# One sweep over x for all eight heads, with the sums of heads 4 to 7 kept in x's place, and scores on halves of the array

## Chip, cores and metric

The kernel runs on the 8 cores of one Trainium2 chip. Each core computes its own share and none waits for another; cores 0 to 3 form one die and 4 to 7 the other. The metric is the device time in microseconds of the slowest core.

## The reference

One decoder layer runs for 512 prompt tokens and for 8 sequences with one new token each (a "sample"), D = 2048, 8 heads of value width 128, 16 query and key heads of width 64, FFN width 5632. Shortened:

```python
xn = rmsnorm(h, g_mix); q, k, v, u = split(xn @ w_in)      # 4 x 1024
q, k = rope(q), rope(k)
w = softmax(q1 k1' * scale) - lam * softmax(q2 k2' * scale)  # causal; per head
o = rmsnorm(w @ v, g_sub) * (1 - lam_init)    # sample: 512 paged keys and values, and its own
pool_out = grouped_matmul(windowed_mean(u) - u, w_pool) * pool_scale
h = h + concat(o, pool_out) @ w_out
gate, up = split(rmsnorm(h, g_ffn) @ w_gate_up)
h = h + (silu(gate) * up) @ w_down
h = h + sigmoid(rmsnorm(h, g_ple) @ w_ple_gate) * (p @ w_ple_proj)
y = rmsnorm(h, g_final)                      # also returned: k, v, pooling state
```

## The kernel before, in words

**Split operands.** Everything is float32, and TensorE multiplies in a rounded format (fp32r). So every operand is split: ScalarE copies it rounded (`high_half`, L865 for weights), VectorE subtracts that copy from it (`low_part`, L386), and three matmuls make one product: high by high, high by low and low by high (L468 to L470 in `rows_chunk`, L486 in `tile`, L521 for the first two key tiles). Each core has 64 prompt rows of its own and two copies of its sample: R = 66 rows. Keys are computed for all T = 516 rows, u for 81 (with the 15 rows ahead of its own).

**The weight stream.** The weights come as 198 chunks of 1 MB (128 partitions by 2048 floats) in a fixed order (`STREAM`) on SP's DMA queue. They land in 16 raw slots, some of which hold x or pages at first; before SP issues a load it waits until VectorE has split what the slot held, or until the slot's other user is done (`FIRST_LOADS`, `NAT_READ`: the queue stands still in the meantime, as it is in order). The split halves have two buffers up to chunk 40 and three after (`SPLIT_SWITCH`). A chunk takes ScalarE two copies and VectorE two subtractions of 128 x 1024, and `rows_chunk` 12 matmuls of 512 columns.

**Order of the stages.** Chunks 0 to 31 follow `PLAN`: eight key tiles, between them four and four chunks for q and for u, then eight for the pooling half of w_out. Chunks 32 to 39 are the value weights (VP0 = 32), 40 to 47 the attention half of w_out (WA0), 48 to 135 gate and up (GU0), 136 to 179 down, 180 to 197 the per-layer input. Each engine's instructions are written out by hand in one order; `high_to(c)` and `low_to(c)` emit the splits of the chunks up to c at that place.

**Scores.** The query matrix of a pair of heads is zero-padded, so `scores(i)` (L590, L591) multiplies with all 128 rows of contraction, half of them zeros; it is plain float32, 512 columns each. ScalarE exponentiates, VectorE masks (L1346) and scales (L1356), `prob_turns` (L613) transposes the 64 by 512 probabilities, which are split into `wt_h` and `wt_l`. VectorE also multiplies the sample's query with its gathered key pages (L1322, L1324).

**Values.** Values aren't computed for all 512 rows. Instead the probabilities mix the rows of x, and the mix is projected: for each of 16 blocks dt of 128 channels, `turn_rows` transposes x high and low (8 transposes, L507, into banks 4 and 5), ScalarE and VectorE copy them back in place (L1013, L1426), `mix_rows` multiplies with the probabilities of four heads (12 matmuls of 256 columns, L649, banks 6 and 7), ScalarE and VectorE split the sum (L1026, L1431) into a double-buffered place beside the own rows, and `project_values` multiplies the value weights of the block with it (8 matmuls of 264 and 132 columns, L669, L670), adding over dt into banks 0 to 3, one per head. A first sweep of 16 steps does this for heads 0 to 3, a second one, without transposes, for heads 4 to 7; mixing runs one step ahead of projection. In the second sweep the sample's part is interleaved: `past_turns`, `new_scores`, softmax, `sample_turns`, `weigh` (L1450), `join_pages` (L1454), `sample_values` (L682).

**After the sweeps.** `take_sums`, `copy_low_sums` bring the sums out, `o_square`, `o_sums` (L690), `o_sqrt` (L1043), `o_norm` (L1470), `o_scale` (L1052) and `o_low` (L1477) norm and split them, for heads 0 to 3 at the end of the second sweep and for heads 4 to 7 after it. Then the eight chunks of w_out (two rows of four column quarters, banks `WO_BANKS`), the residual (`h_add`, L1553), its scaling, squares and splits (L1560, L1104, L1566), its transposes (`h_turns`, L507) and the FFN.

The code at the core of it:

```python
for w, x in ((xh3, wt_h), (xh3, wt_l), (xl3, wt_h)):          # mix_rows
    ins = nc.tensor.matmul(ps[:, 6 + g % 2, 0:4 * OWN], w[:, dt, at], x[:, 4 * s:4 * s + 4, n, :],
...
nc.tensor.matmul(ps[:, bank, :], q3[:, a, i % 2, :], kt[:, a, 0:SEQ], start=True, stop=False)   # scores
```

## Time and profile before

| what | value |
|---|---|
| median of 3 runs | 833.02 us (832.72 to 835.5) |
| the profiled execution | 830.51 us |
| its span, slowest core (3); all cores | 827.8 us; 819.0 to 827.8 |
| TensorE (PE), weight loads (PEld) | 776.1 us (94%), 539.9 us (65%) |
| VectorE (DVE), ScalarE (ACT), GpSimd (POOL) | 615.8 (74%), 497.7 (60%), 22.2 us (3%) |
| chain that ended last | PE 81%, DVE 12%, ACT 3%, DMA 2%, issue 1% |
| DMA | 221.79 MB, mean 268 GB/s |

Times are microseconds from the start of the span, unless marked ns; L12 is line 12 of the kernel. Busy time of an engine doesn't count branches and semaphores. The granted clock is the share of TensorE's full clock that the chip allowed in a stretch: 1.00 is 2.4 GHz, 0.50 is 1.2 GHz, and values between are means. Matmuls are pipelined and overlap, so the distance between their starts tells more than their own durations. A releaser (after "<-") is what ended an idle time.

### The profile page before, as it was taken

How to read it: one execution, taken by the hardware profiler on the slowest of the kernel's cores; microseconds unless marked ns; L12 is line 12 of the kernel's file. 1: busy time of each engine (PE TensorE's matmuls, PEld its weight loads, DVE VectorE, ACT ScalarE, POOL GpSimd, SP SyncE). 2: the span in 40 equal slices, each digit the busy share in tenths (PEclk: the TensorE clock that was granted, in tenths of full speed). 3: DMA queues.
4: the chain of work that ended last, by engine and by line, in shares of the span. 5: the costliest groups of instructions: out<-in, count | busy, mean ns of one | idle time of the engine just before them, and what ended most of it. 6: DMA issues, size and time to landing. Idle time of an engine off the chain costs nothing.

```text
span 827.8 us, 10479 instructions; the slowest of 8 cores (819.0 to 827.8 us)
## 1 busy us (share of the span) xinstructions
PE 776.1 (94%) x4005; PEld 539.9 (65%) x4005; DVE 615.8 (74%) x707; ACT 497.7 (60%) x601; POOL 22.2 (3%) x32
## 2 busy tenths in 40 slices
PE   4889999999899996879999999999999999999995
PEld 4867877777599996435555555555555555555553
DVE  3988587565665574678877888787888877978795
ACT  4865443444343442558776767776676776767874
POOL 1120000100000100000000000000000000000000
...
GB/s 255 318 222 299 185 124 150 225 122 315 214 96 103 150 163 271 287 260 247 339 347 341 338 337 346 344 341 331 340 346 340 340 339 343 338 338 336 340 221 26
DMA packets 35332, 221.79 MB, mean 268 GB/s; under 512 B 3790, under 2 KB 4060, under 8 KB 10448
## 3 DMA queue, kind: packets, MB, share of 16 engines
...
## 4 chain that ended last, share of the span: by engine, by line
PE 81%; DVE 12%; ACT 3%; DMA 2%; issue 1%; SPq 0%; ACTq 0%; DVEq 0%
PE banks L468 20%; PE banks L469 19%; PE banks L470 19%; PE banks L486 7%; DVE w_low L386 5%; PE banks L649 5%; PE banks L507 3%; PE banks L669 2%; PE banks L521 2%; DMA raw<-in_x_t 2%; ACT w_high L865 1%; PE banks L670 1%; PE banks L591 1%; PE banks L590 1%; PE banks L613 1%
## 5 line engine op out<-in xcount | busy, mean ns | idle before, releaser
L468 PE MATMUL banks<-w_high,activations 128*66 128x512 f32 x592 | 246.2, 416 | 0.0
L469 PE MATMUL banks<-w_low,activations 128*66 128x512 f32 x592 | 245.4, 415 | 0.0
L470 PE MATMUL banks<-w_high,activations 128*66 128x512 f32 x592 | 245.4, 415 | 0.0
L386 DVE TENSOR_TENSOR w_low<-raw,w_high 128x1024 fp32r<-128x1024 f32 x146 | 173.2, 1219 | 28.6 <-ACT w_high L865 27.7
L865 ACT ACTIVATE w_high<-raw 128x1024 fp32r<-128x1024 f32 x146 | 148.7, 1052 | 48.3 <-PE banks L470 15.6
L470 PEld LDWEIGHTS banks<-w_high,activations 128*66 128x66 f32 x592 | 86.7, 146 | 60.2 <-issue 0.6
L468 PEld LDWEIGHTS banks<-w_high,activations 128*66 128x66 f32 x592 | 86.7, 146 | 59.0 <-issue 1.3
L469 PEld LDWEIGHTS banks<-w_low,activations 128*66 128x66 f32 x592 | 86.9, 147 | 58.2 <-issue 0.4
L386 DVE TENSOR_TENSOR w_low<-raw_late,w_high 128x1024 fp32r<-128x1024 f32 x52 | 61.7, 1220 | 13.8 <-ACT w_high L865 13.8
L386 DVE TENSOR_TENSOR w_low<-raw_probs,w_high 128x1024 fp32r<-128x1024 f32 x52 | 61.4, 1219 | 9.9 <-ACT w_high L865 9.9
L386 DVE TENSOR_TENSOR w_low<-keys,w_high 128x1024 fp32r<-128x1024 f32 x48 | 56.1, 1218 | 5.4 <-ACT w_high L865 5.3
L865 ACT ACTIVATE w_high<-raw_late 128x1024 fp32r<-128x1024 f32 x52 | 53.4, 1053 | 9.2 <-PE banks L470 9.2
L865 ACT ACTIVATE w_high<-raw_probs 128x1024 fp32r<-128x1024 f32 x52 | 52.8, 1051 | 8.9 <-PE banks L470 8.9
L865 ACT ACTIVATE w_high<-keys 128x1024 fp32r<-128x1024 f32 x48 | 49.5, 1056 | 14.5 <-PE banks L470 14.5
L468 PE MATMUL banks<-w_high,own_split 128*66 128x512 f32 (+1 forms) x96 | 41.0, 427 | 12.6 <-DVE w_low L386 6.3
L386 DVE TENSOR_TENSOR w_low<-qu_rows,w_high 128x1024 fp32r<-128x1024 f32 x34 | 40.8, 1220 | 5.3 <-ACT w_high L865 5.1
L865 ACT ACTIVATE w_high<-qu_rows 128x1024 fp32r<-128x1024 f32 x34 | 35.2, 1054 | 15.2 <-PE banks L486 7.6
L1026 ACT ACTIVATE own_split<-banks 128x256 fp32r<-128x256 f32 x32 | 12.3, 386 | 52.8 <-PE banks L649 52.7
L486 PE MATMUL banks<-x_high,w_high 128*128 128x258 f32 x192 | 42.1, 301 | 1.0 <-DVE w_low L386 1.0
L386 DVE TENSOR_TENSOR w_low<-wide,w_high 128x1024 fp32r<-128x1024 f32 x32 | 38.3, 1221 | 6.4 <-ACT w_high L865 6.3
L470 PE MATMUL banks<-w_high,own_split 128*66 128x512 f32 (+1 forms) x96 | 39.6, 412 | 0.0
L469 PE MATMUL banks<-w_low,own_split 128*66 128x512 f32 (+1 forms) x96 | 39.5, 412 | 0.0
...
## 6 DMA issues: line engine op xcount, KB each, us to landing
...
wide<-in_weights SPq DMA_DIRECT2D x16, 1024.0 KB, 13.5
...
```

The lines of the kernel that those rows point to most:

```text
L386: eng.tensor_tensor(wls[s][:, q], raws[raw_slot(RAW_OF["w", c])][:, q], whs[s][:, q].bitcast(F32), ALU.subtract).then_inc(S["w_low"], 1)
L468: nc.tensor.matmul(out, hi, wh, start=first, stop=False)
L469: nc.tensor.matmul(out, hi, wl, start=False, stop=False)
L470: return nc.tensor.matmul(out, lo, wh, start=False, stop=last)
L486: ins = nc.tensor.matmul(ps[:, b + a, 0:HT], w, x[:, k, a * HT:(a + 1) * HT], start=k == 0 and w is wh and x is xh3, stop=k == KD - 1 and ...
L507: return nc.tensor.transpose(out, in_, ident[0:n, 0:n])
L521: ins = nc.tensor.matmul(ps[:, 2 * t + a, 0:HT], w, x[:, k, a * HT:(a + 1) * HT], start=k == 0 and w is wh and x is xh3, stop=k == KD - 1 ...
L590: nc.tensor.matmul(ps[:, bank, :], q3[:, a, i % 2, :], kt[:, a, 0:SEQ], start=True, stop=False)
L649: ins = nc.tensor.matmul(ps[:, 6 + g % 2, 0:4 * OWN], w[:, dt, at], x[:, 4 * s:4 * s + 4, n, :], start=n == 0 and w is xh3 and x is wt_h, ...
L669: nc.tensor.matmul(ps[:, i, 0:4 * R], whs[slot][:, at], both_moving(dt, g, i), start=dt == 0, stop=False)
L865: nc.scalar.activation(whs[split_slot(c)][:, q], raws[raw_slot(r)][:, q], ACT.Copy).then_inc(S["w_high"], 1)
L1026: nc.scalar.activation(mixed_part(g, 0), mixed_sum(g), ACT.Copy).then_inc(S["xw_high"], 1)
```

## The change

- One sweep over x mixes all eight heads: `mix_rows` has 12 matmuls of 512 columns. The sums of heads 0 to 3 go beside the own rows as before, those of heads 4 to 7 are split and written into x's high rows of the same block, whose last reader is that mix (`kept_part`).
- The second sweep only projects: 16 matmuls of 132, 132, 66 and 66 columns per block, since own and kept rows lie apart.
- `scores(p)` takes a pair of heads at once: each head's half, 64 rows of contraction, goes to its own half of the array and its own bank (6, 7).
- The sample's scores, softmax, page weights and sums stand in the pooling output stage and the first sweep; `sample_values` has 56 columns instead of 2 and stands between the sweeps.
- The pooling output alternates between banks 4 and 3; key tile 7 comes after its second chunk, not its fourth; prob_turns 4 to 7 all stand in that stage.
- At the start chunk 1 goes ahead of x piece 2 and the constants' DMA some loads later; sums of squares stand behind weight splits; `x_stats` follows q chunk 2, and a small square root loads the table ahead.
- 20 raw slots instead of 16 (two new ones from chunk 66 on), others free earlier (as in `FIRST_LOADS`, `TURNED_READ`, `MIXED_READ`), and the third split buffer comes at chunk 37. `SPLIT_SWITCH` was 40.
- The norm of heads 0 to 3 stands under the second sweep; each `h_turns` comes one chunk later. The activations of the FFN are stored interleaved.

The diff, cut to its core:

```diff
-+ [("key", 6)] + [("wo", i) for i in range(4)] + [("key", 7)] + [("wo", i) for i in range(4, 8)])
++ [("key", 6)] + [("wo", 0), ("wo", 1), ("key", 7)] + [("wo", i) for i in range(2, 8)])
+SAMPLE_MIX = 4
+WO_OUT = (4, 3, 4, 3)
+SV = 56
-STREAM = [("x", 0), ("w", 0), ("x", 1), ("x", 2), ("w", 1), ("x", 3)] + [("w", c) for c in range(2, CHUNKS)]
+STREAM = [("x", 0), ("w", 0), ("x", 1), ("w", 1), ("x", 2), ("x", 3)] + [("w", c) for c in range(2, CHUNKS)]
-RAW_ALL = 16
-BEGIN_SLOTS = (0, 1, 2, 7, 14, 8, 15)
-FIRST_LOADS = {28: 9, 29: 14, VP0 + 5: 10, VP0 + 13: 11, VP0 + 15: 12, VP0 + 17: 13, VP0 + 18: 3, VP0 + 20: 4,
-               VP0 + 21: 5, VP0 + 22: 6, VP0 + 26: 7, VP0 + 27: 8}
-LAST_LOADS = {10: DN0 + 30, 11: GU0 + 6, 12: GU0 + 6, 13: GU0 + 6}
-NAT_READ = {11: 4, 12: 8, 13: 12, 3: 12, 4: 16, 5: 16, 6: 16}
+RAW_ALL = 20
+BEGIN_SLOTS = (0, 1, 2, 14, 18, 19, 15)
+FIRST_LOADS = {28: 9, 29: 14, VP0 + 5: 10, VP0 + 8: 3, VP0 + 10: 7, VP0 + 11: 8, VP0 + 12: 4, VP0 + 15: 5, VP0 + 16: 6,
+               VP0 + 18: 11, VP0 + 20: 12, VP0 + 22: 13, VP0 + 34: 16, VP0 + 35: 17}
+LAST_LOADS = {10: DN0 + 30, 11: GU0 + 9, 12: GU0 + 33, 13: GU0 + 65}
+TURNED_READ = {3: 4, 4: 8, 5: KD, 6: KD}
+MIXED_READ = {11: VP0 + 4, 12: VP0 + 5, 13: VP0 + 6}
+ACT_SLOTS = {0: 11, 3: 12, 7: 13}
-SPLIT_SWITCH = WA0
+SPLIT_SWITCH = VP0 + 5
 def split_slot(c):
-    return c % 2 if c < SPLIT_SWITCH else (2, 0, 1)[(c - SPLIT_SWITCH) % 3]
+    return c % 2 if c < SPLIT_SWITCH else (2, 1, 0)[(c - SPLIT_SWITCH) % 3]
...
+elif r == 6:
     sync.dma_start(C[:, :], const).then_inc(S["consts"], 16)
 slot, before = raw_slot(r), RAW_BEFORE[r]
 if kind == "w" and c in FIRST_LOADS and slot in (7, 8):
-    sync.wait_ge(S["osample_ready"], 1)
+    sync.wait_ge(S["v_weighed"], 7)
+elif slot in (16, 17) and before is None:
+    chunk_used(sync, GU0 - 1)
-elif slot in NAT_READ:
-    sync.wait_ge(S["xw_ready"], KD + NAT_READ[slot])
+elif slot in TURNED_READ:
+    sync.wait_ge(S["xw_ready"], TURNED_READ[slot])
+elif slot in MIXED_READ:
+    chunk_used(sync, MIXED_READ[slot])
-def scores(i):
-    bank = 6 + i % 2
-    pe.wait_ge(S["rotated"], i // 2 + 1)
+def scores(p):
+    pe.wait_ge(S["rotated"], p + 1)
     pe.wait_ge(S["q_spread"], 4)
-    if i < 2:
+    if p == 0:
         pe.wait_ge(S["tile_freed"], 3)
     else:
-        pe.wait_ge(S["top_ready"], i - 1)
-    a = i // 2 * 2
-    nc.tensor.matmul(ps[:, bank, :], q3[:, a, i % 2, :], kt[:, a, 0:SEQ], start=True, stop=False)
-    nc.tensor.matmul(ps[:, bank, :], q3[:, a + 1, i % 2, :], kt[:, a + 1, 0:SEQ], start=False,
-                     stop=True).then_inc(S["scores"], 1)
+        pe.wait_ge(S["top_ready"], 2 * p)
+    for a in (2 * p, 2 * p + 1):
+        for half in range(2):
+            rows_ = slice(half * P // 2, (half + 1) * P // 2)
+            ins = nc.tensor.matmul(ps[:, 6 + half, :], q3[rows_, a, half, :], kt[rows_, a, 0:SEQ],
+                                   start=a == 2 * p, stop=a == 2 * p + 1)
+            if a % 2:
+                ins.then_inc(S["scores"], 1)
...
+def turn_rows(dt):
     for bank, x in ((4, xh3), (5, xl3)):
+        if dt:
+            pe.wait_ge(S[("nat_high", "nat_low")[bank - 4]], dt)
+        elif bank == 4:
+            pe.wait_ge(S["h_pooled"], 3)
+        else:
+            pe.wait_ge(S["prob_low"], NH)
+        if dt == SAMPLE_MIX + 3 and bank == 5:
+            pe.wait_ge(S["sample_paired"], 2)
+if dt >= 2:
+    pe.wait_ge(S["xw_low"], 2 * (dt - 1))
 at = slice(n * P, (n + 1) * P)
 for w, x in ((xh3, wt_h), (xh3, wt_l), (xl3, wt_h)):
-    ins = nc.tensor.matmul(ps[:, 6 + g % 2, 0:4 * OWN], w[:, dt, at], x[:, 4 * s:4 * s + 4, n, :],
+    ins = nc.tensor.matmul(ps[:, 6 + dt % 2, :], w[:, dt, at], x[:, :, n, :],
-    pe.wait_ge(S["top_ready"], NH)
-    pe.wait_ge(S["dups_zeroed"], 1)
-elif dt == 0:
+    pe.wait_ge(S["h_pooled"], 4)
+    pe.wait_ge(S["new_scored"], 1)
+elif g == KD:
     pe.wait_ge(S["acc_freed"], 1)
-pe.wait_ge(S["xw_low"], g + 1)
+    pe.wait_ge(S["xw_low"], 2 * KD)
+if g < KD:
+    pe.wait_ge(S["xw_low"], 2 * g + 1)
 for i in range(4):
     if j == 0 and i % 2 == 0:
         low_wait(pe, c, i // 2)
     at = slice(i * Q4 + j * P, i * Q4 + (j + 1) * P)
-    nc.tensor.matmul(ps[:, i, 0:4 * R], whs[slot][:, at], both_moving(dt, g, i), start=dt == 0, stop=False)
-    ins = nc.tensor.matmul(ps[:, i, 0:4 * R].rearrange("p (a l n) -> p a l n", a=2, l=2)[:, :, 0, :],
-                           wls[slot][:, at], high_moving(dt, g, i), start=False, stop=dt == KD - 1)
+    wh, wl = whs[slot][:, at], wls[slot][:, at]
+    if g < KD:
+        nc.tensor.matmul(ps[:, i, 0:4 * R], wh, both_moving(dt, i), start=dt == 0, stop=False)
+        ins = nc.tensor.matmul(ps[:, i, 0:4 * R].rearrange("p (a l n) -> p a l n", a=2, l=2)[:, :, 0, :],
+                               wl, high_moving(dt, i), start=False, stop=dt == KD - 1)
+    else:
+        nc.tensor.matmul(ps[:, i, 0:2 * R], wh, own_moving(dt, 2), start=dt == 0, stop=False)
+        nc.tensor.matmul(ps[:, i, 2 * R:4 * R], wh, kept_moving(dt, i, 2), start=False, stop=False)
+        nc.tensor.matmul(ps[:, i, 0:R], wl, own_moving(dt, 1), start=False, stop=False)
+        ins = nc.tensor.matmul(ps[:, i, 2 * R:3 * R], wl, kept_moving(dt, i, 1), start=False,
+                               stop=dt == KD - 1)
-nc.tensor.matmul(ps[:, 4, 2 * i:2 * i + 2], val_pages[:, 0, i * P:(i + 1) * P], ones[:, 0:2],
+nc.tensor.matmul(ps[:, 4, i * SV:(i + 1) * SV], val_pages[:, 0, i * P:(i + 1) * P], ones[:, 0:SV],
...
-if i == 0:
+if i == 2:
     x_stats()
-tile(4, {4: lambda: scores(0), 5: lambda: scores(1)})
+tile(4, {5: lambda: scores(0)})
-tile(5, {4: lambda: scores(2), 5: lambda: scores(3)})
-tile(6, {3: pooling, 5: lambda: scores(4), 6: lambda: scores(5), 9: pool_out})
+tile(6, {3: pooling, 6: lambda: scores(2), 9: pool_out})
 for i in range(8):
-    if i == 4:
-        tile(7, {})
+    if i == 2:
+        tile(7, {5: lambda: prob_turns(5)})
     pool_out_chunk(i)
-    if i in (1, 3):
-        prob_turns(4 + i // 2)
-    elif i == 5:
-        scores(6)
-        scores(7)
+    if i == 1:
+        prob_turns(4)
+    elif i == 2:
+        past_turns()
+    elif i == 3:
+        scores(3)
+        new_scores()
+    elif i in (5, 6):
+        prob_turns(i + 1)
 turn_rows(0)
 turn_rows(1)
 mix_rows(0)
 turn_rows(2)
 mix_rows(1)
 project_values(0)
-for g in range(1, DT):
-    if g + 2 < KD:
-        turn_rows(g + 2)
-    elif g == KD - 2:
-        prob_turns(6)
-        prob_turns(7)
-    if g + 1 < DT:
-        mix_rows(g + 1)
-    if g == KD:
-        past_turns()
-        new_scores()
-    elif g == KD + 4:
+for dt in range(1, KD):
+    if dt + 2 < KD:
+        turn_rows(dt + 2)
+    if dt + 1 < KD:
+        mix_rows(dt + 1)
+    if dt == SAMPLE_MIX:
         sample_turns()
+    project_values(dt)
+sample_values()
+for g in range(KD, DT):
     project_values(g)
-    if g == KD + 12:
-        sample_values()
-    elif g == KD + 14:
+    if g == KD + 6:
         o_sums(0)
-if i == 0 and n == 1:
+if i == 0 and n == 0:
     o_sums(1)
-if i == 1 and n:
-    h_turns(n - 1)
+if i == 1 and n >= 2:
+    h_turns(n - 2)
-if j == 0 and i == 0:
-    h_turns(3)
+if j == 0 and i < 2:
+    h_turns(2 + i)
-act.wait_ge(S["xw_ready"], KD + 8)
+act.wait_ge(S["xw_ready"], KD)
...
+high_to(26)
 prob_high(5)
-high_to(30)
+high_to(29)
 exp(6)
 exp(7)
+high_to(30)
+prob_high(6)
+high_to(31)
+prob_high(7)
 high_to(VP0)
+nc.scalar.activation(mixed_part(dt, 0), by_head(mixed_sum(dt, 0)), ACT.Copy).then_inc(S["xw_high"], 1)
+nc.scalar.activation(kept_part(dt, 0), mixed_sum(dt, 1), ACT.Copy).then_inc(S["xw_high"], 1)
-    elif g == KD + 2:
+    if g == 2:
         act.wait_ge(S["new_scored"], 2)
         nc.scalar.activation(se, se, ACT.Exp, scale=SCALE, bias=top_s,
                              accum_out=sum_s).then_inc(S["exp_sample"], 1)
     if g % 4 in (1, 2):
-        high_to(value_chunk(g) + 1 + g // 28, g % 4)
-    elif g == 27:
-        high_to(WA0)
-    if g == KD + 13:
-        o_square(0)
-    elif g == KD + 14:
-        o_sqrt(0)
+        high_to(value_chunk(g) + 1, g % 4)
+copy_low_sums(0)
+high_to(VP0 + 5)
+o_square(0)
+high_to(VP0 + 6)
+o_sqrt(0)
+high_to(VP0 + 7)
 o_scale(0)
+high_to(WA0 + 1)
 copy_low_sums(1)
 o_square(1)
-high_to(WA0 + 2)
+high_to(WA0 + 2, 1)
 o_sqrt(1)
-for n in range(4):
-    high_to(WA0 + 6 + n)
-    h_square(n)
-    h_high(n)
-high_to(GU0 + 3)
+for t in range(7):
+    high_to(WA0 + 6 + t, 1)
+    if t >= 3:
+        h_high(t - 3)
+    high_to(WA0 + 6 + t)
+    if 1 <= t < 5:
+        h_square(t - 1)
...
 x_low(1)
+low_to(1)
+x_low(2)
 sum_squares(0)
-x_low(2)
-low_to(1)
+x_low(3)
+low_to(2)
 sum_squares(1)
-x_low(3)
+low_to(3)
 sum_squares(2)
+low_to(4, 1)
 sum_squares(3)
 dve.wait_ge(S["sq_summed"], PIECES)
 nc.vector.tensor_copy(total_own[:, 0:R], total[:, OWN0:OWN0 + R]).then_inc(S["x_summed"], 1)
 nc.vector.tensor_copy(total_own[:, R:UR], total[:, OWN0 - HALO:OWN0]).then_inc(S["x_summed"], 1)
-low_to(3)
-low_to(4)
+low_to(6)
 for n in range(2):
     W.step(nc.vector.reciprocal(rstd[:, n * HT:(n + 1) * HT], rstd[:, n * HT:(n + 1) * HT]))
-    low_to(5 + n)
...
 low_to(25)
+prob_low(4)
+low_to(26)
 add_pooled(0)
-prob_low(4)
+prob_low(5)
 low_to(27)
+rotate(7)
+low_to(28)
+take_past()
+low_to(29)
 add_pooled(1)
-prob_low(5)
-low_to(28)
-rotate(7)
-low_to(30)
-add_pooled(2)
 mask_scores(6)
 mask_scores(7)
+scale_probs(6)
+scale_probs(7)
+dve.wait_ge(S["new_ready"], 1)
+nc.vector.tensor_copy(se[:, SEQ:SEQ + 1], ps[0:16, 2, 0:1]).then_inc(S["new_scored"], 1)
+low_to(30)
+prob_low(6)
+low_to(31)
+add_pooled(2)
+prob_low(7)
 low_to(VP0)
 add_pooled(3)
-nc.vector.memset(xo[:, :, KD * XR:].rearrange("p l (h n) -> p l h n", h=8)[:, :, :, OWN:R].bitcast(F32),
-                 0.0).then_inc(S["dups_zeroed"], 1)
+def xw_low(dt):
+    dve.wait_ge(S["xw_high"], 2 * dt + 2)
+    tt(mixed_part(dt, 1), by_head(mixed_sum(dt, 0)), mixed_part(dt, 0).bitcast(F32), ALU.subtract).then_inc(S["xw_low"], 1)
+    tt(kept_part(dt, 1), mixed_sum(dt, 1), kept_part(dt, 0).bitcast(F32), ALU.subtract).then_inc(S["xw_low"], 1)
-for g in range(1, DT):
+for g in range(1, KD):
     if g + 2 < KD:
         nat_low(g + 2)
-    elif g == KD - 2:
-        prob_low(6)
-        prob_low(7)
-    if g + 1 < DT:
+    if g + 1 < KD:
         xw_low(g + 1)
-    if g == KD:
-        take_sums(0)
+    if g == SAMPLE_MIX:
+        take_pairs()
     if g % 4 in (1, 2):
-        low_to(value_chunk(g) + 1 + g // 28, g % 4)
-    elif g == 27:
-        low_to(WA0)
-    if g == 3:
-        scale_probs(6)
-    elif g == 4:
-        scale_probs(7)
-    elif g == KD:
-        take_past()
-        dve.wait_ge(S["new_ready"], 1)
-        nc.vector.tensor_copy(se[:, SEQ:SEQ + 1], ps[0:16, 5, 0:1]).then_inc(S["new_scored"], 1)
-    elif g == KD + 1:
+        low_to(value_chunk(g) + 1, g % 4)
+    if g == 1:
         dve.wait_ge(S["past_copied"], 1)
         dve.wait_ge(S["new_scored"], 1)
         W.step(nc.vector.tensor_reduce(top_s, se, AX.X, ALU.max))
         W.wait()
         ts(top_s, top_s, -SCALE, None, ALU.mult).then_inc(S["new_scored"], 1)
-    elif g == KD + 3:
+    elif g == 3:
         dve.wait_ge(S["exp_sample"], 1)
         W.step(nc.vector.reciprocal(coef_s, sum_s))
         W.wait()
         W.step(tt(coef_s, coef_s, sign_s, ALU.mult))
         W.wait()
         ts(se, se, coef_s, None, ALU.mult).then_inc(S["sample_scaled"], 1)
-    elif g == KD + 5:
-        dve.wait_ge(S["sample_turned"], 1)
-        p3 = ps[:, 5, 0:64].rearrange("p (n h c) -> p n h c", n=NPG, c=2)
-        q2_ = ps[0:4, 5, 64:80].rearrange("p (h c) -> p h c", c=2)
-        W.step(nc.vector.tensor_copy(ws, p3[:, :, :, 0]))
-        W.step(nc.vector.tensor_copy(ws_new, q2_[:, :, 0]))
-        W.wait()
-        tt(ws, ws, p3[:, :, :, 1], ALU.add).then_inc(S["sample_paired"], 1)
-        tt(ws_new, ws_new, q2_[:, :, 1], ALU.add).then_inc(S["sample_paired"], 1)
-    elif KD + 6 <= g < KD + 10:
-        weigh(g - KD - 6)
-    elif g == KD + 10:
-        join_pages(0, 1, 2)
-    elif g == KD + 11:
+    elif g in (SAMPLE_MIX + 1, SAMPLE_MIX + 2):
+        for n in range(2):
+            weigh(2 * (g - SAMPLE_MIX - 1) + n)
+    elif g == SAMPLE_MIX + 3:
+        join_pages(0, 1, 4)
         join_pages(2, 3, 4)
-    elif g == KD + 12:
+    elif g == SAMPLE_MIX + 4:
         join_pages(0, 2, 6)
-    elif g == KD + 13:
-        o_sample(0)
+take_sums(0)
+low_to(VP0 + 5)
+o_sample(0)
+low_to(VP0 + 6)
 o_norm(0)
+low_to(VP0 + 7)
+o_low(0)
+low_to(WA0 + 1)
 take_sums(1)
-o_low(0)
 o_sample(1)
 low_to(WA0 + 2)
 o_norm(1)
-for n in range(4):
-    low_to(WA0 + 6 + n)
-    h_add(n, WO_BANKS[n], WA0 + 5 + n)
-    h_scale(n)
-    h_low(n)
-low_to(GU0 + 3)
+for t in range(7):
+    if t >= 3:
+        h_scale(t - 3)
+    low_to(WA0 + 6 + t, 1)
+    if t >= 3:
+        h_low(t - 3)
+    if 1 <= t < 5:
+        h_add(t - 1, WO_BANKS[t - 1], WA0 + 4 + t)
+    low_to(WA0 + 6 + t)
```

## Rows read from the trace of the kernel before

**Rows 1.** The two dies: median span of their cores, mean granted TensorE clock

```profile
die 0 (median of its cores): 826.4 us, clock 0.919
...
die 1 (median of its cores): 821.9 us, clock 0.956
```

**Rows 2.** Windows: start:end us, busy of PE, PEld, DVE, ACT, POOL, clock, DMA share, GB/s

```profile
57.50:112.00 54.50, 53.84 (x358) 45.39 (x359) 40.06 (x67) 21.92 (x30) 2.06 (x3) 0.95 0.67 216
...
177.70:220.80 43.10, 39.50 (x217) 27.62 (x215) 29.35 (x35) 19.54 (x23) 1.29 (x2) 1.00 0.70 224
...
220.80:272.00 51.20, 50.33 (x439) 50.12 (x440) 27.43 (x45) 22.49 (x40) 0.00 (x0) 1.00 0.36 123
...
272.00:310.70 38.70, 37.03 (x324) 36.42 (x323) 24.93 (x45) 15.72 (x28) 4.79 (x5) 1.00 0.52 168
...
314.50:318.60 4.10, 4.04 (x19) 4.00 (x19) 0.00 (x0) 0.00 (x0) 0.00 (x0) 0.50 0.99 304
...
333.30:337.30 4.00, 4.00 (x10) 2.26 (x11) 2.53 (x5) 2.32 (x3) 0.55 (x1) 0.50 1.09 289
...
371.00:800.00 429.00, 429.00 (x1770) 254.72 (x1769) 355.26 (x332) 309.47 (x335) 0.57 (x1) 0.89 0.98 334
...
170.00:173.20 3.20, 3.20 (x31) 3.20 (x31) 2.26 (x8) 0.93 (x4) 0.00 (x0) 1.00 0.84 271
```

**Rows 3.** Waits on core 4 from 600 to 815 us: total, times, longest

```profile
ACT w_high L865 <- DMA wide<-in_weights: 5.2, 3, 3.4
```

**Rows 4.** Chain of waits, first sweep: start us, us, what

```profile
231.62 0.88 PE banks L507 x8
...
232.51 1.42 PE banks L649 x12
...
234.84 0.88 PE banks L507 x8
```

**Rows 5.** TensorE's timeline from 310 us; in brackets, idle before and its releaser

```profile
314.56 3.57 PE L682 MATMUL banks<-const_sb,keys 128*128 128x2 f32 x16 [3.62 <-DVE keys L1454]
...
333.29 0.69 PE L468 MATMUL banks<-w_high,own_split 128*66 128x512 f32 x1 [6.08 <-DVE own_split L1477]
```

**Rows 6.** Waits from 220.8 to 371 us: total, times, longest

```profile
PE banks L507 <- DVE products L1553: 5.5, 4, 2.1
```

**Rows 7.** TensorE's timeline at the start

```profile
28.76 0.42 PE L521 MATMUL banks<-x_high,w_high 128*128 128x258 f32 x1 [2.39 <-DVE w_low L386]
...
50.18 0.39 PE L470 MATMUL banks<-w_high,x_low 128*66 128x512 f32 x1
...
51.57 0.40 PE L470 MATMUL banks<-w_high,x_low 128*66 128x512 f32 x1
...
53.55 0.44 PE L468 MATMUL banks<-w_high,x_high 128*66 128x512 f32 x1 [0.90 <-DVE w_low L386]
...
57.53 0.36 PE L486 MATMUL banks<-x_high,w_high 128*128 128x258 f32 x1 [0.99 <-DVE w_low L386]
```

**Rows 8.** Chain of waits, pieces with a count

```profile
100.37 0.86 PE banks L590 x2
...
117.93 0.84 PE banks L613 x8
...
169.76 3.52 PE banks L568 x32
```

**Rows 9.** TensorE's timeline, wait for a weight split of the u stage

```profile
146.30 0.71 PE L468 MATMUL banks<-w_high,own_split 128*81 128x512 f32 x1 [2.26 <-DVE w_low L386]
```

**Rows 10.** Groups by form: busy us, mean ns of one, idle before, releaser

```profile
L386 DVE TENSOR_TENSOR w_low<-raw,w_high 128x1024 fp32r<-128x1024 f32 x146 | 173.2, 1219 | 28.6 <-ACT w_high L865 27.7
...
L1431 DVE TENSOR_TENSOR own_split<-banks,own_split 128x256 fp32r<-128x256 f32 x32 | 13.5, 423 | 30.8 <-ACT own_split L1026 30.8
...
L1426 DVE CAST x_low<-banks 128x512 fp32r<-128x512 f32 x16 | 11.0, 687 | 7.1 <-PE banks L507 7.1
...
L1470 DVE RECIPROCAL wide<-wide 128x264 f32<-128x264 f32 x2 | 3.6, 1802 | 5.1 <-ACT wide L1043 5.1
```

185 lines of the change are left out of this document (94 added, 91 removed).

## Prediction

> **What bounds the kernel now.** I read the cores first [rows 1]: the slowest core and its die end at 826 to 828 us, the other die at 822 us with a higher granted clock. Then the busy time by stretch [rows 2]. From 371 us to the end the FFN runs with TensorE busy all the time at a clock of 0.89, VectorE at 355 of 429 us and the DMA engines at 0.98. On the slow die the matmuls end last there. On the other, ScalarE waits for weights that have not landed: the largest group after 600 us, for one slot, has 5.2 us in three waits [rows 3]. So the FFN has two limits close together, and whatever is gained ahead of it moves the end only if its first matmul comes earlier and the weights do too.
>
> Ahead of the FFN I read the chain of waits and TensorE's timeline. One step of the first sweep over x is 8 transposes (0.88), 12 matmuls of 256 columns (1.42) and the value projection, which fills the rest: transposes start at 231.62 and 234.84, so a step takes 3.22 us and the 8 projection matmuls 0.92, 0.114 each [rows 4]. These steps have no stalls. Afterwards they do: 3.62 us before the sample's value matmuls, 6.08 before the output projection [rows 5], and 5.5 us in four waits of the h transposes [rows 6]. The clock follows: 0.50 from 314.5 to 318.6 and from 333.3 to 337.3 [rows 2].
>
> **Part by part.** One profiled execution, 830.51 us, with a span of 827.8 on its slowest core, carries the sum; it is 2.5 us under the median of 833.02, so I subtract the sum from the median.
>
> *Start.* w1 goes ahead of x2, the constants later, and w_low of chunk 1 no longer stands behind sums of squares. TensorE's wait of 2.39 us at 28.76 [rows 7] goes mostly; x2 lands a transfer later, which takes about 1 back: -1.5, and -1 for a stretch run at a lower clock after that wait (0.50 after other waits [rows 2]). The two reciprocals, between weight splits now, follow them: waits of 0.90 and 0.99 go [rows 7]: -2.
>
> *Scores on halves.* A pair of heads takes 8 instructions of 512 columns at 0.43 (two are 0.86) [rows 8], 3.44 us, beside two switches of the matmul order. After, 8 instructions use half of the rows each. Bounds: 3.44 if they run one after another, 1.72 if two at a time; a switch fewer saves 0.4 either way. But in the u stages it is VectorE that ends last: TensorE waits 2.26 us for w_low at 146.30 [rows 9], behind masks, page products and scaling, which start when both heads of a pair are done. Serial halves make that chain 0.8 later twice, side by side 1.1 earlier twice; in the other two pairs TensorE itself keeps 0.4 or 2.1. Ends: +0.8 and -6.4. No row is nearer to one, so the middle: -3. The Trainium skill, TensorEngine Tiling (Array Packing), Key Properties and Performance Considerations, says that a contraction of up to 64 rows can run as two tiles in parallel, and that a change of tiling mode drains the engine; by it the sum would be 3 us better, less the drains; no run here shows it yet.
>
> *Pooling output stage, 177.7 to 220.8.* prob_turns 6 and 7, past_turns and new_scores come in (about 2.4 us: 8 small matmuls are 0.84 [rows 8]); two alternating banks remove waits for add_pooled, TensorE being busy only 39.5 of 43.1 us [rows 2]. I keep 1.5 of the 3.6 us idle for new waits: net 0. SP, POOL: the page gather on POOL's queue is issued before the sweep instead of in its second half, as new_scores comes before it; VectorE uses it from step 5, 20 us later. The constants' transfer is moved past two weight and two x transfers on SP's queue; its first reader is x_stats, later too.
>
> *First sweep.* Per step: 8 transposes 0.88, 12 matmuls of 512 columns, 8 of the projection 0.92. Such matmuls start 0.23 apart in a stretch without waits (six of them from 50.18 to 51.57) [rows 7]: 2.76. The step is 4.56, sixteen are 73, and with 2 us of stalls, at its start and there, 75. VectorE has per step x_low 0.69, two sum splits of 0.42 and in every second one a w_low of 1.22 [rows 10]; in steps 5 and 6 two page products of w_low's size come on top, 5.2 in all, which the one step that the mixing runs ahead absorbs but for 1 us. The mixing saves only 0.1 us a step: columns count, and they are the same.
>
> *Second sweep.* No mixing, but 16 projection matmuls in a step in place of 8, of 132 and 66 columns. Bounds: 66 columns after a load of 128 take 0.110 (3.52 for 32) [rows 8], the present projection 0.114. A matmul this short costs its weight load, whatever its columns. 256 times 0.11: 28. If the clock is half, the same load-bound kind takes 0.223 (3.57 for 16) [rows 5]. I take 0.11. Sample values before it: 16 at 0.11, 1.8, which also hides take_sums(0).
>
> Together 75 + 28 + 1.8 and 1 for waits, 106, against 112.5 now (220.76 to 333.29): -6.5. The wait for o_low goes because heads 0 to 3 are normed under the second sweep; next late is o_low(1), about 13 us after that sweep by its copies, root, reciprocal and two weight splits in between, against 11 us of four chunks.
>
> *Output projection to the second FFN chunk, 333.29 to 370.9, 37.6 us.* Nine chunks of 12 matmuls at 0.23 and transposes are 27. h_turns one chunk later takes the four waits (5.5) away, no idle keeps the clock up, a third split buffer comes earlier. VectorE then ends last: eight chunks of 2.44 are 19.5; four steps of an add (0.69) and two operations of 264 columns (0.42) 6; sums and norm of heads 4 to 7, a reciprocal of 1.80 and some six of 0.42 [rows 10], 4.5: 30 in all. -7.6.
>
> *Supply.* Slots for weights come sooner: two new ones, pages' slots after v_weighed rather than osample_ready, x's after 4, 8 and 16 steps of the one sweep. Chunk 55 now waits for the split of chunk 42, in the output projection (chunks 40 to 47); after, for that of 40, ahead of it, and the projection itself starts 15 us earlier: 25 us sooner, more than TensorE gains. In the FFN a slot comes round after 14 chunks, not 12. The DMA engines, at 0.36 and 0.52 in the two sweep stretches [rows 2], have the room. If that cover is gone the price is the supply rival below. The FFN's own instructions are unchanged: 0.
>
> Sum: -2.5 -2 -3 +0 -6.5 -7.6 = -21.6, rounded with the early exp, table load and x_stats moves (-1) to -23. Forecast 810 us, own range 802 to 818.
>
> **Rivals.** *The clock falls in the second sweep* (ends slower). For: TensorE then only runs short matmuls behind loads for 28 us; the nearest in kind, at 314.5, stood at 0.50 throughout, after an idle, and dense matmuls from 333.3 on began at 0.50 too [rows 2]. Against: 31 of 66 columns from 170.0 to 173.2 kept 1.00 [rows 2]. But that one lasts a ninth of the new stretch, and is plain float32, in which 512 columns cost 0.43 against 0.23 [rows 7, 8], so that its 66 columns stream for longer than the new ones'. Price: 256 x (0.223 - 0.11) = 29, less 5 for those before the fall, plus 3 for the output projection's start: 27, time 837. It decides if more than 22 us is lost. The Trainium skill, TensorE: Matmul & The Clock Gate, Part 1, has the clock of 2.4 GHz granted only to a recently busy engine, 1.2 GHz otherwise; by that rule this is the outcome; in the rows at 0.50 the trace agrees.
>
> *VectorE keeps what TensorE gains*: it is at 29 to 40 of each 43 to 54 us in front, and the end of the output projection hangs on it. Front gain 2, projection gain 4: 821.
>
> *Halves not side by side*: the change doesn't do what it says there. +3.8: 814.
>
> *Weights late*: if the slots gain nothing, the fast die's cores are starved after 600 us and the end comes only some 8 us earlier: 825. Against: slot counts.
>
> **Numbers.** Chances: forecast 0.48, clock 0.27, VectorE 0.12, halves 0.08, weights 0.05. The point is the forecast's. The range 802 to 839 leaves out the tails. About 0.3%, 2.5 us, is what a measurement of this kernel can tell from no change. Faster: all but the clock case, 0.73, and its lower part 0.04; same 0.06; slower 0.17.
>
> **What would show it.** Second sweep 28 us at a clock of 1.00 with matmuls 0.11 apart, or over 50 at 0.50. A sweep step 4.56. Two L-numbers of scores with starts a few ns apart, a pair in 1.7. No idle over 1 us before the output projection, h transposes without waits. FFN's first gate chunk at about 345. Core 4's waits for DMA after 600 gone. It would be wrong if 512-column mixing draws the clock below 1.00, if steps take over 5 us, or if the FFN's rate falls on the slow die as the other is no longer starved.

## The result and the profile after

The changed kernel takes 839.09 us (median of 5; 835.81 to 839.72) where the kernel before takes 833.02 in the same comparison: a ratio of 1.0062, 95% interval 1.0036 to 1.0087. It is slower by 0.6%, just outside my range (802 to 839) and 29 us from the 810 that I took. The profiled execution took 835.81 us; its slowest core, 4, has a span of 834.0.

The chain that ended last and the two dies of the changed kernel:

```profile
PE 60%; DMA 25%; DVE 9%; ACT 3%; issue 2%; SPq 1%; ACTq 0%; DVEq 0%
```

```profile
die 0 (median of its cores): 828.6 us, clock 0.956
die 1 (median of its cores): 829.2 us, clock 0.957
```

DMA was 2% of that chain and is 25%. Before, the other cores of the slowest one's die had 2 to 3% and those of the other die 13 to 17%; now all eight have 21 to 25%, so late weights are part of the chain on every core and not on one die only. The windows of core 4 (columns as in [rows 2]) are the pooling output stage, the first sweep, the end of the second sweep, the output projection with the first FFN work, and two stretches of the FFN:

```profile
185.00:229.00 44.00, 42.70 (x260) 31.03 (x259) 31.00 (x43) 20.08 (x25) 8.79 (x6) 0.96 0.74 239
229.00:302.00 73.00, 72.12 (x436) 62.52 (x435) 41.04 (x71) 26.00 (x55) 0.00 (x0) 1.00 0.45 161
...
312.00:359.00 47.00, 47.00 (x221) 46.79 (x220) 10.94 (x11) 8.06 (x9) 0.00 (x0) 0.50 0.61 221
359.20:387.00 27.80, 24.83 (x108) 14.69 (x109) 23.73 (x30) 18.97 (x25) 0.80 (x1) 0.95 0.66 201
387.00:600.00 213.00, 211.71 (x948) 125.99 (x948) 186.69 (x179) 163.76 (x179) 0.00 (x0) 1.00 0.98 331
600.00:800.00 200.00, 188.68 (x817) 109.38 (x816) 162.36 (x154) 140.21 (x152) 0.57 (x1) 0.99 1.00 336
```

The third row is the result in one line: 47 us with TensorE busy all the time, at half its clock. Its timeline there, one head of one block:

```profile
330.19 0.46 PE L708 MATMUL banks<-own_split,w_high 128*128 128x132 f32 x1
330.45 0.42 PE L709 MATMUL banks<-x_high,w_high 128*128 128x132 f32 x1
330.66 0.36 PE L710 MATMUL banks<-own_split,w_low 128*128 128x66 f32 x1
330.83 0.40 PE L711 MATMUL banks<-x_high,w_low 128*128 128x66 f32 x1
331.05 0.46 PE L708 MATMUL banks<-own_split,w_high 128*128 128x132 f32 x1
```

The four matmuls start 0.86 us after the four before them, 0.215 each, the distance that [rows 5] gave for loads at half clock. The first sweep is as forecast: in the chain of waits transposes begin at 234.68 and 239.18, 4.5 us apart, and hold 0.87 of it, the mixing 2.73. Over the whole sweep a step is 4.57 (73.1 us for sixteen).

```profile
234.68 0.87 PE banks L537 x8
235.55 2.73 PE banks L680 x12
...
239.18 0.88 PE banks L537 x8
```

Where the time went, as means over the 8 cores of one profile each, in us; the landing is worked out from the bytes that the trace shows on SP's queue. The last three columns are from the chips of the experiments (e6 and e9 ran on one, e16 on another), on each of which the kernel before takes 822 to 824 in the median; one experiment (e9) is shown ahead of its turn:

```
stretch                                   before  changed | before  changed  e9
start to first scores                       99.7    107.3 |   99.0    105.4   99.8
first scores to first mix                  123.4    118.8 |  122.4    118.5  117.8
first mix to output projection             109.8    127.0 |  109.7    127.6  106.2
output projection to first FFN matmul       32.3     27.8 |   32.2     28.1   27.0
first FFN matmul to the end                458.9    447.4 |  453.6    442.1  443.2
end of span                                824.1    828.2 |  816.9    821.7  794.0
weights of chunk 64 landed                 387.3    389.8 |  385.3    389.1  361.7
```

Two stretches are worse than before: the start (+6 to +8) and the sweeps (+17 to +18). In some of the runs below pairs of neighbouring cores, or a whole die, stood at a clock of 0.81 in the front stages; "undisturbed" are the other cores, and the runs in which no core did.

### The profile page after: what moved, and what is told of

It is laid out like the page before. It is cut to its first block, busy times and chain, and to the rows that moved or that the text cites. A ratio compares the mean times of both kernels' runs of the same rounds, so it can differ in the third digit from the quotient of the medians.

```text
span 834.0 us, 10298 instructions; the slowest of 8 cores (821.9 to 834.0 us)
## 1 busy us (share of the span) xinstructions
PE 775.5 (93%) x3941; PEld 541.0 (65%) x3941; DVE 610.7 (73%) x706; ACT 493.3 (59%) x602; POOL 25.8 (3%) x32
## 4 chain that ended last, share of the span: by engine, by line
PE 60%; DMA 25%; DVE 9%; ACT 3%; issue 2%; SPq 1%; ACTq 0%; DVEq 0%
PE banks L498 12%; PE banks L499 11%; PE banks L500 11%; PE banks L516 8%; DMA raw<-in_weights 6%; PE banks L680 5%; DVE w_low L395 5%; DMA raw_own<-in_weights 5%; DMA raw_probs<-in_weights 4%; DMA raw_late<-in_weights 4%; DMA qu_rows<-in_weights 4%; DMA products<-in_weights 3%; PE banks L708 2%; PE banks L537 2%; ACT w_high L908 2%
## 5 line engine op out<-in xcount | busy, mean ns | idle before, releaser
L498 PE MATMUL banks<-w_high,activations 128*66 128x512 f32 x592 | 234.4, 396 | 13.4 <-DVE w_low L395 9.7
L500 PE MATMUL banks<-w_high,activations 128*66 128x512 f32 x592 | 232.6, 393 | 0.0
L499 PE MATMUL banks<-w_low,activations 128*66 128x512 f32 x592 | 232.5, 393 | 0.0
L395 DVE TENSOR_TENSOR w_low<-raw,w_high 128x1024 fp32r<-128x1024 f32 x130 | 153.1, 1219 | 36.6 <-ACT w_high L908 35.7
L908 ACT ACTIVATE w_high<-raw 128x1024 fp32r<-128x1024 f32 x130 | 132.0, 1052 | 47.7 <-PE banks L516 24.3
L498 PEld LDWEIGHTS banks<-w_high,activations 128*66 128x66 f32 x592 | 80.7, 136 | 72.9 <-DVE w_low L395 9.0
L500 PEld LDWEIGHTS banks<-w_high,activations 128*66 128x66 f32 x592 | 80.7, 136 | 56.4 <-issue 0.2
L395 DVE TENSOR_TENSOR w_low<-raw_own,w_high 128x1024 fp32r<-128x1024 f32 x84 | 98.5, 1219 | 15.9 <-ACT w_high L908 15.8
L908 ACT ACTIVATE w_high<-raw_own 128x1024 fp32r<-128x1024 f32 x84 | 85.5, 1053 | 18.9 <-DMA raw_own<-in_weights 10.3
L395 DVE TENSOR_TENSOR w_low<-raw_probs,w_high 128x1024 fp32r<-128x1024 f32 x44 | 51.6, 1219 | 8.6 <-ACT w_high L908 8.3
L516 PE MATMUL banks<-x_low,w_high 128*128 128x258 f32 x192 | 39.2, 286 | 0.0
L516 PE MATMUL banks<-x_high,w_low 128*128 128x258 f32 x192 | 39.2, 286 | 0.0
## 6 DMA issues: line engine op xcount, KB each, us to landing
queries<-in_weights SPq DMA_DIRECT2D x10, 1024.0 KB, 22.8
```

The costliest lines, as they stand in the source:

```text
L395: eng.tensor_tensor(wls[s][:, q], raws[raw_slot(RAW_OF["w", c])][:, q], whs[s][:, q].bitcast(F32), ALU.subtract).then_inc(S["w_low"], 1)
L498: nc.tensor.matmul(out, hi, wh, start=first, stop=False)
L499: nc.tensor.matmul(out, hi, wl, start=False, stop=False)
L500: return nc.tensor.matmul(out, lo, wh, start=False, stop=last)
L516: ins = nc.tensor.matmul(ps[:, b + a, 0:HT], w, x[:, k, a * HT:(a + 1) * HT], start=k == 0 and w is wh and x is xh3, stop=k == KD - 1 and ...
L908: nc.scalar.activation(whs[split_slot(c)][:, q], raws[raw_slot(r)][:, q], ACT.Copy).then_inc(S["w_high"], 1)
```

## The experiments

### The second sweep

**e2.** Each matmul of the second sweep streams its columns twice, the second time into unused columns of the same bank (block 0 alone keeps one of its four plain). Loads and results are otherwise as in the change. The first of the four, shortened:

```diff
-nc.tensor.matmul(ps[:, i, 0:2 * R], wh, own_moving(dt, 2), start=dt == 0, stop=False)
+nc.tensor.matmul(twice(i, 0, 2, 4 * R), wh, own_twice(dt, 2), start=dt == 0, stop=False)
...
+def own_twice(dt, parts): return bass.AP(xo, dt * XR, [[2 * XO, P], [0, 2], [XO, parts], [1, R]])
+def twice(i, at, parts, apart): return bass.AP(ps, i * Q4 + at, [[8 * Q4, P], [apart, 2], [R, parts], [1, R]])
```

> The changed kernel, where each matmul of the second sweep streams its columns twice, the second time into unused columns of the same bank: 264, 264, 132 and 132 columns instead of 132, 132, 66 and 66, with as many instructions and weight loads. Theory (the clock falls because the matmuls stream few columns between loads): the granted clock stays at 1.00 in the second sweep, which takes 28 to 31 us instead of 54, and as every slot for weights then comes free 24 us sooner the kernel takes 812 to 818. Rival (the clock falls for another reason, such as plain length of a stretch that is bound by loads): clock 0.50, sweep 54 to 57, 839 or more. Second rival (the clock stays, but the weights' stream is bound by something else): sweep 30, total over 830.

Measured: 806.42 us, ratio to before 0.9812 (0.9784 to 0.9840); the clock stays at 1.00 and the stretch from the sample's values to the last projection takes 32.9 us instead of 53.7. That stretch on core 4:

```profile
303.30:336.20 32.90, 32.90 (x277) 32.75 (x277) 16.45 (x21) 12.91 (x15) 0.81 (x1) 1.00 0.91 297
```

The same results with more columns take 21 us less there. The theory holds, though the sweep is 2 us longer than it said, and the total 6 us below its range.

**e5.** The same with the start as before (e4, below).

> Both: columns streamed twice in the second sweep, and the start as before. If the two losses are separate and add up: 804 to 810, with the FFN's first chunk at about 344 on core 4. If the stream of weights has a limit of its own (3.1 us a chunk from chunk 64 on): over 815 and waits for weights on all cores from 500 us on.

Measured: 803.82, ratio 0.9753 (0.9725 to 0.9781), undisturbed cores of the profiled run ending at 792.7 to 801.2. Both gains are there, the total at the lower edge of the first case, but ScalarE waits for weights near the end, as the second case has it.

**e9.** Only the high weights' matmuls twice, on the start as before; with e5 this is the fastest form. The diff leaves out block 0, whose second matmul stays plain.

```diff
-nc.tensor.matmul(ps[:, i, 0:2 * R], wh, own_moving(dt, 2), start=dt == 0, stop=False)
-nc.tensor.matmul(ps[:, i, 2 * R:4 * R], wh, kept_moving(dt, i, 2), start=False, stop=False)
+nc.tensor.matmul(twice(i, 0, 2, 4 * R), wh, own_twice(dt, 2), start=dt == 0, stop=False)
+nc.tensor.matmul(twice(i, 2 * R, 2, 2 * R), wh, kept_twice(dt, i, 2), start=False, stop=False)
```

> The start as before, and in the second sweep only the matmuls of the high weights stream twice: 264, 264, 66 and 66 columns a head and block, 660 in all against 396 in the change, 528 in the run with the low ones doubled and 792 with all. If the clock follows the columns in all: it stays at 1.00 if it does with 528, and may with 660; the sweep then takes 30 to 31 us and the kernel 800 to 805. If it falls: sweep 54, 830 to 833.

Measured: 799.36 and 800.77 in the undisturbed runs, ratio 0.9774 (0.9711 to 0.9837) over all that were compared. The windows of core 3, columns as above, are the sweep with the sample's values and two stretches of the FFN:

```profile
288.20:321.20 33.00, 33.00 (x278) 32.85 (x276) 16.43 (x21) 12.93 (x15) 0.81 (x1) 1.00 0.94 282
349.00:600.00 251.00, 251.00 (x1117) 149.29 (x1116) 220.39 (x210) 193.66 (x211) 0.00 (x0) 0.99 1.00 340
600.00:790.00 190.00, 173.70 (x752) 100.62 (x749) 153.09 (x151) 131.53 (x150) 0.57 (x1) 0.98 0.91 310
```

**e7.** Only the low weights' matmuls twice, so that all four have 132 columns, on the start as before (block 0 has one plain low matmul more per head instead).

> The start as before, and in the second sweep only the matmuls of the low weights stream their columns twice: four of 132 columns a head and block instead of 132, 132, 66 and 66; none of them takes longer than its weight load at full clock. If the 66-column matmuls alone draw the clock down: it stays at 1.00, the sweep takes 28 to 29 us and the kernel 800 to 803. If it is the columns in all that count and 528 for 16 loads of four heads are still too few: clock 0.50, sweep 54, 830 to 833.

Measured: neither case, but both. Some cores keep the clock through the sweep and some lose it, others in each run. Windows of core 0 and then of core 3 in one execution, from the sample's values to the last projection:

```profile
291.00:322.30 31.30, 31.30 (x279) 31.15 (x278) 16.11 (x21) 12.78 (x15) 0.82 (x1) 1.00 0.90 257
```

```profile
291.00:346.50 55.50, 55.50 (x280) 55.21 (x280) 16.29 (x21) 12.98 (x15) 0.81 (x1) 0.55 0.68 211
```

The same instructions on both: 31.3 us at 1.00, 55.5 at 0.55. As the slowest core counts, nine of ten runs took 815.95 or more and one 799.16.

**e13.** Blocks 0 to 7 as in e9, blocks 8 to 15 as in the change (the pair of forms under `if dt < 8`).

> The start as before; blocks 0 to 7 of the second sweep stream the high weights' matmuls twice, blocks 8 to 15 are as in the change. Theory (the clock follows the columns that TensorE streams): it stays at 1.00 in the first half of the sweep, 16.5 us, falls to 0.50 a few us after block 8 begins, and the second half takes 22 to 26 us; the total is 808 to 812. Rival (once the clock has held through the beginning, it holds): second half 14.3 us, total 798 to 800.

Measured: core 0 runs its first plain block from 308.15, and the clock falls 5 us later; windows of it:

```profile
289.00:306.50 17.50, 17.19 (x143) 17.00 (x143) 8.06 (x14) 6.89 (x8) 0.81 (x1) 1.00 0.73 162
306.50:313.00 6.50, 6.50 (x59) 6.50 (x59) 5.92 (x6) 4.78 (x6) 0.00 (x0) 0.99 0.97 329
313.00:331.00 18.00, 18.00 (x87) 18.00 (x86) 3.72 (x4) 2.11 (x2) 0.00 (x0) 0.50 1.00 339
```

The second half takes 22.8 us, at the bottom of what the theory said, and the total is 809.73 and 810.32 in undisturbed runs (812.36 in the median of all). TensorE had no idle time before the fall, so it wasn't a stall. Nor was it a faster run of loads: four matmuls with their loads take 0.45 us in the plain form while the clock is full and 0.47 to 0.48 in e9.

### The start

**e4.** The whole start as before: transfers, constants, orders on ScalarE and VectorE, x_stats after the first q chunk.

```diff
-STREAM = [("x", 0), ("w", 0), ("x", 1), ("w", 1), ("x", 2), ("x", 3)] + ...
+STREAM = [("x", 0), ("w", 0), ("x", 1), ("x", 2), ("w", 1), ("x", 3)] + ...
-low_to(1); x_low(2); sum_squares(0); x_low(3); low_to(2); sum_squares(1); low_to(3); sum_squares(2); low_to(4, 1); sum_squares(3)
+sum_squares(0); x_low(2); low_to(1); sum_squares(1); x_low(3); sum_squares(2); sum_squares(3)
```

> The changed kernel with its start as before: the order of x and w transfers, the constants' DMA, the order of sums of squares and splits on ScalarE and VectorE, x_stats after the first q chunk, no early square root. Theory (all of the start's loss is in these edits): first scores at 98 to 101 on all cores, total 829 to 832. Rival (the start was late through what the pages' gather or the new slots do): scores over 104, total over 836.

Measured: first scores at 99.8; 821.37 to 824.08 in its undisturbed runs, 5 to 8 us below what I expected. The ratio, 1.0041 (0.9987 to 1.0095), has others in it. All of the start's loss is in these edits, and undoing them alone brings the kernel back to about the time before.

**e1.** x_stats alone moved back (`if i == 2` to `if i == 0`).

> The changed kernel with x_stats back behind the first q chunk instead of the third; nothing else. Theory (the moved x_stats holds ScalarE at the root, 9.25 us idle at 54.9 on core 4, and the splits of the next weights stand behind it): that wait shrinks to under 3 us, the first scores come at 104 to 106 on core 4 instead of 112, and the kernel takes 832 to 834 instead of 839. Rival (the start is late because of the order of transfers, chunk 2 landing at 31.8): scores stay at 110 or later, 838 to 840.

Measured: first scores at 107.4 in the mean, 829.88 us, where the changed kernel takes 828.03 (e16). The theory fell: on core 3 TensorE now waits 9.16 us in front of x_stats, for sums that are only ready at 49.

```profile
49.40 1.23 PE L560 MATMUL banks<-scores_sb,const_sb 128*128 128x258 f32 x2 [9.16 <-DVE scores_sb L1279]
```

**e10 and e11** divide the start between transfers and engines (both with the second sweep as in e9).

> The changed kernel with the high weights' matmuls of the second sweep streaming twice, and of its start only the transfers as before (x2 ahead of w1, the constants after the second half of chunk 0); the orders on ScalarE and VectorE and x_stats stay as changed. With the whole start as before the first scores come at 99.8 us (mean of the cores), with the whole changed start at 106 to 107. If the transfers' order costs it: 100 to 102, total 800 to 802. If the engines' order costs it: 105 or more, total 804 to 806.

> The other half: transfers as changed, but sums of squares, splits, x_stats and the root in the order of before. If the engines' order costs the 7 us: first scores at 99 to 101, total 799 to 801. If the transfers do: 105 or more, 804 to 806. If both are needed, each half gives some 103.

Measured: first scores at 108.6 with the old transfers and the new engines' order (808.15 and 812.01 in undisturbed runs, more than either case said); at 102.0 with the new transfers and the old order, or 100.7 on the undisturbed die (800.67 in the one undisturbed run). It is the engines' order.

**e14 and e15** keep the changed transfers, have the second sweep as in e9, and put all sums of squares ahead of the splits of chunks 2 to 4 (on ScalarE `x_square(2)`, `x_square(3)` ahead of `high_to(2)`); e15 has x_stats after the first q chunk too.

> The changed kernel with the high weights' matmuls of the second sweep streaming twice, and of its start one thing undone: on ScalarE and VectorE all sums of squares stand ahead of the splits of chunks 2 to 4 again; x_stats stays behind the third q chunk, the transfers as changed. Theory A (sums spread between the splits keep the q chunks waiting and the root late): first scores at 102 to 104, against 106 to 108. Theory B (x_stats behind the third q chunk holds the root as long as it stands there): the q chunks' waits of 2 us go but the root stays at 53 or later, scores at 105 or more.

> The same with x_stats behind the first q chunk as before. Theory A and B together (either alone is not enough: with late sums x_stats waits for them, with a late x_stats early sums are of no use): root at 44 to 47, first scores at 99 to 101, total as with the whole start as before, 799 to 801. If the early square root or the split of chunk 4 ahead of the root also costs: 103 or more.

Measured: first scores at 105.1 (104.0 on undisturbed cores) and 101.1; e15 takes 802.10, ratio 0.9741 (0.9714 to 0.9768). e14's median, 813.28, is that of disturbed cores in every run. Both of e15's figures lie at or just above the top of what was expected. ScalarE's timeline at the root in the changed kernel (core 4), in e14 and in e15 (core 0):

```profile
54.90 0.69 ACT L956 ACTIVATE rstd<-banks,const_sb 128x516 f32<-128x516 f32 x1 [9.25 <-PE banks L562]
```

```profile
50.82 0.69 ACT L971 ACTIVATE rstd<-banks,const_sb 128x516 f32<-128x516 f32 x1 [5.38 <-PE banks L574]
```

```profile
46.07 0.68 ACT L971 ACTIVATE rstd<-banks,const_sb 128x516 f32<-128x516 f32 x1
```

L562 and L574 are the last matmuls of x_stats. Theories A and B are both needed: e1 has B alone and gains nothing (107.4), e14 has A alone and gains about 2 against e2 (106.2), e15 has both and gains 5. In the changed kernel VectorE stands idle at first, since its sums are queued behind a split whose weights come late:

```profile
35.32 2.36 DVE L395 TENSOR_TENSOR w_low<-products,w_high 128x1024 fp32r<-128x1024 f32 x2 [4.30 <-ACT w_high L908]
```

Afterwards each 2.4 us split alternates with 2.6 us of sums, slower than a chunk of 12 matmuls (2.8), and the q chunks wait (1.90 and 2.34 us on core 4). And x_stats stands right ahead of the first chunk whose split is queued behind the root on ScalarE, so that nothing covers the root:

```profile
58.00 0.69 PE L498 MATMUL banks<-w_high,x_high 128*66 128x512 f32 x1 [3.13 <-DVE w_low L395]
```

With x_stats after the first q chunk, the second chunk, already split, covers it.

### Scores, ring, and the two kernels on the chips of the experiments

**e8.** e5 with the score matmuls contracting all 128 rows (`rows_ = slice(0, P)`).

> The start as before and columns twice in the second sweep, but each of the 8 score matmuls of a pair contracts all 128 rows, half of them zeros, as in the kernel before. Side by side the pair takes 1.99 us in the changed kernel; one after another it should take 3.4 to 3.6. Theory (two halves run at the same time): the first transpose of x comes 3 to 5 us later than with halves, and the total is 2 to 4 above that kernel, 806 to 808. Rival (VectorE's masks and splits end last there, so the pair's speed is hidden): within 1 us.

The first pair in the timeline, changed kernel and then e8:

```profile
112.01 1.99 PE L621 MATMUL banks<-keys,queries 64*128 64x512 f32 x8
```

```profile
99.25 3.59 PE L632 MATMUL banks<-keys,queries 128*128 128x512 f32 x8
```

First scores to first mix take 121.2 us, against 117.8 in e9 and 118.5 in the changed kernel: halves are worth 3. The total is 802.15 (800.91 to 802.57 in undisturbed runs), within 1 to 2 us of e5 and e9, as the rival had it. But cores with an undisturbed clock end at 797.3 in the mean, 3 later than e9's (794.1) and 1 later than e5's (796.3), so how much of the 3 reaches the end stays open. The stage goes with the theory.

**e12.** e9 without the two slots of chunks 66 and 67.

> The start as before, the high weights' matmuls of the second sweep streaming twice (800.8 and 799.4 in undisturbed runs), and the two new slots of chunks 66 and 67 left out. Theory (the weights' stream is busy without a break from the second FFN chunks on, so that the whole time is set by when it gets there, and a longer ring lets it run ahead only at the beginning): chunk 64 lands at 358 to 360 as there, but chunks 66 to 78 come up to 6 us later, 804 to 807. Rival (TensorE's start of the FFN sets the end, the ring does nothing): 800.

Measured: chunk 66 lands 6.3 us after chunk 64, as in e9, and chunk 80 after 51.4 instead of 49.9. No run is undisturbed, and the 809.01 is that of the disturbed cores; the others end at 792.6 to 801.7, in the mean 797.6 against 794.1 in e9 on another chip. So the theory's 6 us aren't there, and the two slots are worth some 2 to 4 us at most; the rival's nothing isn't shown either.

**e6 and e16.** The kernel before and the changed one, each as it is, on the chips of the experiments.

> The kernel before, unchanged, for its profile on the chip that the experiments use. Theory (the clock of 0.81 in its FFN belongs to the chip of the first profile, not to the kernel): the granted clock in the FFN is 1.00 on both dies, TensorE gains on the weights, and the end comes at 812 to 818 with ScalarE waiting for weights after 600 us on every core. Rival (the old order of work draws the lower clock): 0.81 for about 15 of 24 us on one die as in the first profile, end at 826.

> The changed kernel itself on the chip of the experiments. First scores at 106 to 108, second sweep 54 us at a clock of 0.50, FFN at 1.00, 828 to 831, a ratio of 1.006 to 1.010 against the kernel before, as x_stats alone (829.9) changed nothing.

Measured: 822.19 for before, clock 0.99 to 1.00 in the FFN of both dies; 828.03 for the change, ratio 1.0066 (1.0041 to 1.0091). The 0.89 of [rows 2] in the FFN belongs to the chip or the moment. The kernel before then runs out of weights too; waits of its core 4 from 570 to 800 us (total, times, longest):

```profile
ACT w_high L865 <- DMA raw<-in_weights: 11.2, 12, 1.6
ACT w_high L865 <- DMA keys<-in_weights: 10.7, 10, 1.8
```

## Why the prediction was wrong, point by point

**The choice among the cases** failed. The step that failed is the second sweep at 0.11 us a matmul, 28 us at full clock: it ran at 0.50 and took 53.7 with the sample's values. The rival in which the clock falls had that: 0.50, over 50 us. I gave it 0.27 and the forecast 0.48. That its total of 837 is within 3 us of 839.09 is partly luck: it shares the forecast's start, 11 to 12 us too early, and an FFN that it has at 0 and that became 11.5 shorter. What misled me was the row from 170.0 to 173.2 in [rows 2], 31 short matmuls that kept 1.00. I had noted myself that it is plain float32, whose 66 columns stream for longer, and a ninth as long; those were reasons to set it aside, and I halved it instead. e2, e7 and e13 show the cause: with as many loads and no idle time, TensorE keeps its clock when more columns stream between the loads. The Trainium skill, TensorE: Matmul & The Clock Gate, Part 1, has 2.4 GHz granted only to a recently busy engine. Read with the profile's busy column, that would have kept the clock: the column says 47.00 of 47.00 us where the clock was 0.50. The measurement decides: a busy share of 100% in a profile is no sign that the clock is full.

**Price of the clock**: 27 forecast. In the sweep it is 20.8 (53.7 against 32.9 in e2), or 22 against core 0 of e7; in the total 22 (e4's 822 against 800 in e9).

**Start**: -4.5 forecast, +6 to +8 measured, the second step that failed. I costed the reordered sums, splits and x_stats by the waits that they would remove, and not by what is queued behind them: VectorE's sums behind a late weight, ScalarE's next split behind the root. I wrote that the reciprocals "follow" the splits and never asked when the root itself would come. By itself this made the forecast too low by 11 to 12 us, even with a full clock.

**Scores on halves**: -3 between +0.8 and -6.4; 3.4 measured for the stage. Side by side a pair takes 1.99, above the 1.72 of the bound and well below 3.59; the two matmuls of a step start 0.007 us apart. The sentence of the Trainium skill, TensorEngine Tiling (Array Packing), on two row tiles in parallel agrees with these two rows. The rival without the overlap fell. With the pooling stage (0 forecast) the stretch from scores to mix gained 3.9 to 4.6.

**First sweep**: 75 forecast, 73.1 measured from the first mix to the sample's values, which leaves out the first transposes; a step is 4.57 against 4.56. The whole of both sweeps was to take 106 from the first transposes on, 112.5 in the kernel before; from the first mix on it is 109.8 before and 106.2 in e9, 3.6 less where 6.5 was forecast, and the padding is part of the rest.

**Output projection**: -7.6 forecast for the 37.6 us to the second FFN chunk; on core 4 they are 31.5 (359.2 to 390.7), so -6.1. The waits in front of the h transposes go, and one of 2.39 us before the first FFN matmul comes instead. The profile names no releaser for it; the last link of the chain ahead of it is VectorE's split of h, ending at 386.77:

```profile
386.87 0.41 PE L498 MATMUL banks<-w_high,activations 128*66 128x512 f32 x1 [2.39 <-issue]
```

**Supply**: "25 us sooner" for chunk 55 was wrong in the change, where it lands at 346.8 against 348.6, since the sweep whose end frees its slots is slow; with the clock kept (e9) it lands 16.7 sooner. The rest I had only half seen. The FFN with a clock of 1.00 eats weights faster than they come, so the end follows the stream: from e6 to e16, e4 and e9 the landing of chunk 64 moves by +3.8, -3.4 and -23.6 us and the end of span by +4.8, -1.8 and -22.9, while the first FFN matmul moves by +16.3, +9.5 and -12.5.

**FFN**: 0 forecast, -11.5 measured in the change and -10.4 in e9, a third term that failed. Weights of chunk 64 now land 38 us ahead of its first matmul (e16: 389.1 and 426.7), 27 in the kernel before (e6: 385.3 and 412.1), so that near the end TensorE waits less for weights. This lead isn't a fruit of the slow sweep: e9, which keeps the clock, has 36 (361.7 and 397.9), and from e4 to e9 a sweep 20 us shorter brings the end 21 us forward. So the two losses cost their full length, and the whole is only 5 to 6 us slower because other stretches gained: from e6 to e16 +6.4 and +17.9 stand against -3.9 (scores and pooling), -4.1 (output projection) and -11.5. The longer ring and the slots freed earlier are the likely source of the lead; e12 tested two of the slots alone, and the rest is not shown. The rival of late weights (825) had a stream that sets the end, but the slots did gain.

**VectorE keeps the gains** (821) fell as it was priced, as e9 shows. But VectorE still ends last in places, the u stage above all, where TensorE's wait for a split is 2.69 us now and was 2.26 [rows 9]:

```profile
155.48 0.46 PE L498 MATMUL banks<-w_high,own_split 128*81 128x512 f32 x1 [2.69 <-DVE w_low L395]
```

**The sum**: the total of e9 is 22 below before and my sum was 23, but that is luck and doesn't confirm the terms. By stretch, e9 against e6 has +0.8 at the start (forecast -4.5), -4.6 from scores to mix (-3), -3.5 in the sweeps with their padding (-6.5), -5.2 in the output projection (-7.6) and -10.4 in the FFN (0).
